# Seven norms of a four-layer kernel, split into two halves of the tokens

## The chip, the cores and the metric

The kernel runs on one core of a Trainium2 chip. The metric is the device time of one execution in microseconds (us), taken as the median of several runs. A separate execution was recorded by the hardware profiler; every time of a single instruction below comes from that one. All times are in us unless marked ns. Engines are named TensorE (PE; PEld its weight loads), VectorE (DVE), ScalarE (ACT), GpSimd (POOL) and SyncE (SP).

## The reference

Input x is 512 tokens of 1024 features, in float32. Four layers follow each other; each is a mixer (an attention) and a convolutional feed-forward of width 2816, each with a norm. The first two layers norm ahead of the mixer and of the feed-forward, the last two behind them:

```
for i in range(2):                     # nsa, then swa
    x = x + mixer_i(rms_norm(x, norm_mix[i]))
    x = x + conv_ffn(rms_norm(x, norm_ffn[i]))
h = rms_norm(x, norm_final)
for i in range(2):                     # diff, then fox
    h = layer_norm(ALPHA * h + mixer_i(h), ln1_g[i], ln1_b[i])
    h = layer_norm(ALPHA * h + conv_ffn_2(h), ln2_g[i], ln2_b[i])
```

A norm works on each token alone: `rms_norm` divides by the root of the mean square over the 1024 features, `layer_norm` first takes the mean away, and adds a bias behind the gain. So a norm needs every feature of a token before it can scale the first one, but nothing of another token.

## The kernel before

**Layout.** Features lie on the 128 partitions and tokens in the columns: x is 8 tiles (KT) of 128 features by 512 tokens, held in SBUF as X for the whole program. Weights stream from HBM in chunks of 512 KB into a ring of four slots (`raw`). GpSimd splits each chunk into a rounded part WH and a remainder WL (L587, L588, L590, 0.29, 1.07 and 2.43, so 3.8 a chunk); the other operand is split alike, into HH and HL for the normed x, GH and GL for the feed-forward's inner tiles. A product of two float32 tiles is then three matmuls of 512 columns: high by high, low by high, high by low (L855 to L857). There are 380 chunks.

**Order.** Each engine has its program written out by hand, and counting semaphores order them against each other. No scheduler moves anything. SyncE fetches chunks in order as slots come free; at the start it also loads x in four transfers of 512 KB (L523), and at the end stores eight tiles of 256 KB (L573).

**Norms.** There are nine, k = 0 to 8. Norms 1 and 3 (LATE) have a treatment of their own. The other seven, 0, 2, 4, 5, 6, 7 and 8, are built alike; 0 to 4 are rms norms, 5 to 8 layer norms, and 8 ends the program. What comes ahead of one is an out projection (norms 5 and 7: the eighth output tile's products are the last) or the second half of a feed-forward's down products (norms 2, 4, 6, 8: eleven chunks into four output tiles, the last two chunks going tile by tile in `down_last`). Each output tile is added to X by VectorE (`residual`, L2654 to L2658). ScalarE squares a tile (L1535), VectorE adds the squares of tiles 1 to 6 into WK[4] (L2128), and in layer norms the tiles themselves into WK[5] (L2123). TensorE sums over the partitions with a matrix of ones: `first_sums` (L899, L901) for the six added tiles, within the last products; then, in `norm`, the last tile and its square (L910, L912). Behind these sums it runs 12 (rms) or 18 (layer norm) products that nobody uses, `keep_busy` (L888). ScalarE makes the row factor with Ln and Exp (L1548 or L1545, L1550). In layer norms VectorE makes the variance (L2140, L2142) and takes the mean from tiles 0 to 3 (L2134), GpSimd from tiles 4 to 7 (`centre_late`, L619). Then tile by tile: VectorE scales (L2177, or L2169 in layer norms), ScalarE rounds into HH (L1561, or L1558 with gain and bias; in layer norms also into X, L1566), and the remainder HL is made by VectorE for even tiles (L2150) and by GpSimd for odd ones (`norm_lo`, L626).

**Behind a norm.** `first_two` takes the next stage's first two chunks together: for each of the eight tiles it waits for HL and makes the three matmuls of either chunk, 48 in all. From the third chunk on the products run chunk by chunk. On GpSimd, in front of norms 2, 4 and 6, `split(done, q["proj_chunk"] + 3)` splits three chunks of the coming mixer, and `norm_lo` follows; in front of norms 5 and 7 `merged` ends with the split of the third gate-and-up chunk, and `norm_lo` follows.

## Time and profile before

| | us |
|---|---|
| median of three runs | 2569.78 |
| the runs | 2565.02, 2569.78, 2570.32 |
| the profiled execution | 2566.58 |
| its span, first to last instruction | 2564.8 |
| TensorE busy in it | 2470.7 |
| GpSimd busy in it | 1801.8 |
| VectorE busy in it | 1338.8 |
| ScalarE busy in it | 801.7 |

The profiled execution stands 3.2 below the median. The span leaves out 1.8 around the first and the last instruction. A matmul of 512 columns is recorded as 0.39 but the next one starts 0.23 later, since matmuls overlap in the array; so gaps of TensorE are best read from the starts in the timeline. The clock column of the table of stretches is the share of TensorE's full clock (2.4 GHz) that was granted: 1.00 or 0.50, which is 1.2 GHz.

### The profile page before, as it was taken

Reading aid. Unit: us, or ns where it says so; the run is one execution under the profiler, and the core shown is the slowest. Engines: PE = TensorE matmul, PEld = TensorE weight load, DVE = VectorE, ACT = ScalarE, POOL = GpSimd, SP = SyncE. Lnnn points to the kernel's source line nnn. Section 1 sums busy time; section 2 is a strip of 40 time slices with the busy share of each in tenths; the row PEclk is TensorE's granted clock in tenths of the full one; section 3 lists DMA queues with packets and bytes.
Section 4 is the critical chain, followed back from the end, with each engine's and each line's share of the span. In section 5 each row is a group of like instructions: output and inputs, shape, how many; then the busy total and the mean of one; then the engine's idle time right before and its main releaser. Section 6 shows DMA issues by size and latency. Waiting matters only on the chain.

```text
span 2564.8 us, 33711 instructions
## 1 busy us (share of the span) xinstructions
PE 2470.7 (96%) x11622; PEld 2047.8 (80%) x11622; DVE 1338.8 (52%) x2225; ACT 801.7 (31%) x1718; POOL 1801.8 (70%) x1589
## 2 busy tenths in 40 slices
PE   9989899999999999999999989999999999999997
PEld 7877778888877788888877767888877887788886
DVE  7777756666126666663178865333116545533312
ACT  3366643111017731110045543111005563311101
POOL 7856677666668876666688987666677658766664
PEclk9999999999999999999999999999999999999999
DMA  4300012322322033323222212323322222223332
GB/s 144 116 24 26 25 37 96 98 93 96 98 82 66 26 107 98 98 92 101 90 83 66 66 50 82 94 94 98 99 90 68 66 75 66 78 95 98 98 98 74
DMA packets 58116, 208.59 MB, mean 81 GB/s; under 512 B 6496, under 2 KB 6752, under 8 KB 58016
## 3 DMA queue, kind: packets, MB, share of 16 engines
q1 hardware_dynamic: 57744, 206.88, 25.1%
q8 instruction: 60, 0.98, 0.2%
q10 hardware_dynamic: 272, 0.39, 0.0%
q14 instruction: 40, 0.33, 0.0%
HBM read 205.09 MB, written 2.16 MB: 81 GB/s over the span
## 4 chain that ended last, share of the span: by engine, by line
PE 53%; POOL 6%; DVE 4%; ACT 2%; issue 1%; DMA 1%; ACTq 0%; DVEq 0%; SPq 0%; POOLq 0%
PE PS L855 17%; PE PS L857 17%; PE PS L856 17%; POOL WL L590 2%; POOL WH L588 1%; DVE PC L2561 1%; PE PS L1240 1%; POOL RQ L653 1%; POOL RQ L646 0%; POOL WH L587 0%; DMA raw<-stream 0%; DVE PS L2107 0%; PE PS L1219 0%; PE PS L1220 0%; PE PS L1265 0%
## 5 line engine op out<-in xcount | busy, mean ns | idle before, releaser
L590 POOL TENSOR_TENSOR WL<-raw,WH 128x1024 fp32r<-128x1024 f32 x380 | 921.5, 2425 | 31.7
L855 PE MATMUL PS<-HH,WH 128*128 128x512 f32 x2272 | 898.1, 395 | 30.8 <-DVE HL L2150 13.9
L857 PE MATMUL PS<-HH,WL 128*128 128x512 f32 x2272 | 889.6, 392 | 0.0
L856 PE MATMUL PS<-HL,WH 128*128 128x512 f32 x2272 | 889.1, 391 | 0.0
L855 PEld LDWEIGHTS PS<-HH,WH 128*128 128x128 f32 x2272 | 429.1, 189 | 129.7 <-issue 26.0
L857 PEld LDWEIGHTS PS<-HH,WL 128*128 128x128 f32 x2272 | 428.9, 189 | 90.8
L856 PEld LDWEIGHTS PS<-HL,WH 128*128 128x128 f32 x2272 | 429.3, 189 | 86.9 <-issue 1.0
L587 POOL TENSOR_TENSOR WH<-raw,SC 128x32 fp32r<-128x32 f32 x380 | 110.2, 290 | 501.0 <-DMA raw<-stream 484.5
L588 POOL TENSOR_SCALAR WH<-raw 128x992 fp32r<-128x992 f32 x380 | 407.2, 1072 | 0.0
L855 PE MATMUL PS<-GH,WH 128*128 (+1 forms) x704 | 275.5, 391 | 0.0
L857 PE MATMUL PS<-GH,WL 128*128 (+1 forms) x704 | 273.9, 389 | 0.0
L856 PE MATMUL PS<-GL,WH 128*128 (+1 forms) x704 | 273.9, 389 | 0.0
L2062 ACT ACTIVATE WK<-PS,PR 128x512 f32<-128x512 f32 x88 | 68.5, 779 | 551.5 <-PE PS L857 313.2
L1535 ACT ACTIVATE WK<-X 128x512 f32<-128x512 f32 x72 | 45.3, 632 | 546.8 <-DVE X L2656 290.5
L2716 DVE TENSOR_TENSOR GL<-WK,GH 128x512 f32 x88 | 153.6, 1746 | 10.8
L856 PEld LDWEIGHTS PS<-GL,WH 128*128 128x128 f32 x704 | 132.2, 188 | 28.3 <-issue 1.0
L855 PEld LDWEIGHTS PS<-GH,WH 128*128 128x128 f32 x704 | 132.2, 188 | 28.1 <-issue 1.0
L857 PEld LDWEIGHTS PS<-GH,WL 128*128 128x128 f32 x704 | 132.2, 188 | 27.5
L2705 DVE SCALAR_TENSOR_TENSOR WK<-PS,PR,WK 128x511 f32<-128x511 f32 x88 | 65.9, 749 | 164.7 <-ACT WK L2062 152.2
L2656 DVE SCALAR_TENSOR_TENSOR X<-X,PS 128x512 f32<-128x512 f32 x32 | 21.9, 684 | 228.4 <-PE PS L857 228.4
L2713 DVE TENSOR_TENSOR WK<-WK,PS 128x512 f32<-128x512 f32 x88 | 60.5, 687 | 141.8 <-PE PS L857 109.5
L2065 ACT ACTIVATE WK<-WK 128x512 f32<-128x512 f32 x88 | 55.7, 633 | 251.5 <-DVE WK L2708 251.5
(350 smaller groups left out, 3357.9 us busy)
## 6 DMA issues: line engine op xcount, KB each, us to landing
raw<-stream SPq DMA_DIRECT2D x380, 512.0 KB, 3.4
X<-x SPq DMA_DIRECT2D x4, 512.0 KB, 5.1
out<-X SPq DMA_DIRECT2D x8, 256.0 KB, 2.1
PR<-params SPq DMA_DIRECT2D x1, 536.0 KB, 8.3
spare_raw_nsa<-stream SPq DMA_DIRECT2D x1, 512.0 KB, 3.5
spare_raw_swa<-stream SPq DMA_DIRECT2D x1, 512.0 KB, 4.4
spare_raw_diff<-stream SPq DMA_DIRECT2D x1, 512.0 KB, 4.5
spare_raw_fox<-stream SPq DMA_DIRECT2D x1, 512.0 KB, 4.4
```

The costliest lines, as they stand in the source:

```text
L587: pool.tensor_tensor(hi[:, 0:32], raw[:, w, 0:32], ones, ALU.mult)
L588: pool.tensor_scalar(hi[:, 32:], raw[:, w, 32:], 1.0, 1.0, ALU.mult, ALU.mult).then_inc(chunk_hi, 1)
L590: pool.tensor_tensor(WL[:, w], raw[:, w], hi.bitcast(F32), ALU.subtract).then_inc(chunk_split, 1)
L855: pe.matmul(to, h, his[k], start=start and k == 0, stop=False)
L856: pe.matmul(to, h, los[k], start=False, stop=False)
L857: last = pe.matmul(to, l, his[k], start=False, stop=stop and k == n_k - 1)
L1535: act.activation(WK[:, t % 2], tile(X, t), ACT.Square, scale=D ** -0.5).then_inc(squared, 1)
L2062: act.activation(WK[:, y], PS[:, 2 * y], ACT.Identity, scale=param("conv", cw + 2), bias=param("conv", cw + 3)).then_inc(conv_first, 1)
L2065: act.activation(WK[:, 2 + y], WK[:, y], ACT.Silu).then_inc(silu_done, 1)
L2705: own.link(dve.scalar_tensor_tensor(out=WK[:, y, 1:S], in0=PS[:, 2 * y, 0:S - 1], scalar=param("conv", cw + 1), in1=WK[:, y, 1:S], op0=ALU ...
L2713: dve.tensor_tensor(WK[:, 4 + y], WK[:, 2 + y], PS[:, 2 * y + 1], ALU.mult).then_inc(gated, 1)
L2716: dve.tensor_tensor(tile(GL, f), WK[:, 4 + y], tile(GH, f).bitcast(F32), ALU.subtract).then_inc(g_ready, 1)
```

## The change

The 512 columns are cut into a left half (columns 0 to 255, z = 0) and a right half (256 to 511, z = 1), and each of the seven norms goes through twice, once for either half, with semaphores for each side.

- **Products ahead of a norm.** The last out tile (norms 5, 7), the last down chunk (norms 2, 4) or the last two (norms 6, 8; HALVED_CHUNKS) are multiplied for the left columns and then for the right ones, each matmul 256 wide: 24 matmuls of 512 per tail tile or chunk become 48 of 256. The right products into a bank wait until VectorE has read the left half of the same bank.
- **Residuals, squares, additions** go by halves from tile TAIL[k] on.
- **Sums.** `norm_sums(k, 0)` stands among the right products, `norm_sums(k, 1)` among the first products of the next stage, ahead of the left tile that `sums_ahead` names (4 at norm 0, 2 at norms 2, 4 and 6, 0 at norms 5 and 7). `keep_busy` is gone at all these norms.
- **First two chunks.** `first_two_halved` takes all left tiles 0 to 7, then all right ones.
- **Tiles.** POOL_TILES lists the tiles whose HL GpSimd makes on either side, and, in layer norms, also X: L724 is that product with gain and bias. In rms norms 2 and 4 these are all odd ones on the left and tiles 1 and 3 on the right.
- **GpSimd's splits.** Ahead of norms 2, 4 and 6 it splits two chunks, and the third behind the whole norm; at norm 0 it splits three chunks first.
- **Both ends.** x comes in as eight transfers of 256 KB, the right halves and the parameters behind the first chunk of weights, and goes out as sixteen of 128 KB.

```diff
...
+WHOLE = tuple(k for k in range(9) if k not in LATE)
+TAIL = {0: 0, 2: 4, 4: 4, 5: 7, 6: 4, 7: 7, 8: 4}
+ODD = (1, 3, 5, 7)
+POOL_TILES = {0: ((), ODD), 2: (ODD, (1, 3)), 4: (ODD, (1, 3)), 5: (ODD, ODD), 6: (ODD, (1, 3)), 7: (ODD, ODD), 8: (ODD, ODD),
+              1: ((), ()), 3: ((), ())}
+SUMS_BANK = {k: (4, 6 if k in (5, 7) else 0) for k in WHOLE}
+MEANS_BANK = {k: (5, 7 if k in (5, 7) else 1) for k in WHOLE}
+RIGHT_OUT_BANK = 3
+HALVED_CHUNKS = {2: 1, 4: 1, 6: 2, 8: 2}
...
+            def load_x(z):
+
+                for j in range(KT // 2):
+                    to = X[:, 2 * j * S:2 * (j + 1) * S].rearrange("p (t c) -> p t c", c=S)[:, :, z * HALF:(z + 1) * HALF]
+                    src = x_in[:, 2 * j * S:2 * (j + 1) * S].rearrange("p (t c) -> p t c", c=S)[:, :, z * HALF:(z + 1) * HALF]
+                    sp.dma_start(to, src).then_inc(x_landed[z][j], 16)
+
+            load_x(0)
             for c in range(SLOTS):
                 sp.dma_start(raw[:, c], stream[place_in_stream(c, layers)]).then_inc(raw_landed[c], 16)
+                if c == 0:
+                    sp.dma_start(PR[:], params).then_inc(params_landed, 16)
+                    load_x(1)
...
-            for t in range(KT):
-                sp.wait_ge(normed, 3 * KT + t + 1)
-                sp.dma_start(out[:, t * S:(t + 1) * S], tile(X, t)).then_inc(out_landed, 16)
-            sp.wait_ge(out_landed, 16 * KT)
+            for z in range(2):
+                for t in range(KT):
+                    wait_kept(sp, 8, t, z)
+                    sp.dma_start(out[:, t * S + z * HALF:t * S + (z + 1) * HALF], part_of(X, t, z)).then_inc(out_landed, 16)
+            sp.wait_ge(out_landed, 16 * 2 * KT)
...
+            def centre(k, z):
+
+                pool.wait_ge(mean_kept[z], k - 4)
+                for t in range(CENTRED_BY_DVE, KT):
+                    pool.tensor_tensor(part_of(X, t, z), part_of(X, t, z), work(4, z), ALU.add).then_inc(centred_pool[z], 1)
+
+            def norm_tiles(k, z):
+
+                kind, gain, bias = NORMS[k]
+                for t in POOL_TILES[k][z]:
+                    if kind == "ln":
+                        pool.wait_ge(scaled_x[z], KT * whole_norms(k) + t + 1)
+                        pool.tensor_scalar(part_of(X, t, z), work(t % 4, z), param("norms", gain * KT + t),
+                                           param("norms", bias * KT + t), ALU.mult, ALU.add).then_inc(normed[z][1], 1)
+                    if k == 8:
+                        continue
+                    if kind == "ln":
+                        wait_kept(pool, k, t, z)
+                    pool.wait_ge(h_hi[z], hi_count(k, t, z))
+                    pool.tensor_tensor(part_of(HL, t, z), normalised(k, t, z), part_of(HH, t, z).bitcast(F32), ALU.subtract
+                                       ).then_inc(h_lo[z][1], 1)
+
+            def norm_rest(k):
+
+                for z in range(2):
+                    if NORMS[k][0] == "ln":
+                        centre(k, z)
+                    norm_tiles(k, z)
...
                 if n == 0:
-                    split(0, 2)
-                    norm_lo(0, (1, 3))
-                    split(2, 3)
-                    norm_lo(0, (5, 7))
+                    split(0, 3)
+                    norm_rest(0)
                 else:
-                    split(done, q["proj_chunk"] + 3)
-                    norm_lo(2 * n)
+                    split(done, q["proj_chunk"] + 2)
+                    norm_rest(2 * n)
+                    split(q["proj_chunk"] + 2, q["proj_chunk"] + 3)
                 done = q["gu_chunk"] + 3
...
+            def halves_of(c, k_norm, banks, k, z, ys=(0, 1)):
+
+                wait_lo(pe, k_norm, k, z)
+                for y in ys:
+                    last = products((c + y) % SLOTS, bank_part(banks[y], z), [part_of(HH, k, z)], [part_of(HL, k, z)], 1,
+                                    k == 0, k == CT - 1, k)
+                    if k == CT - 1 and z == 1:
+                        last.then_inc(chunk_used, 1)
+
+            def first_two_halved(c, k_norm, banks, sums_ahead):
+
+                if k_norm == 0:
+                    pe.wait_ge(chunk_split, c + 1)
+                    for k in range(4):
+                        halves_of(c, k_norm, banks, k, 0, (0,))
+                    pe.wait_ge(chunk_split, c + 2)
+                    for k in range(4):
+                        halves_of(c, k_norm, banks, k, 0, (1,))
+                else:
+                    pe.wait_ge(chunk_split, c + 2)
+                for k in range(4 if k_norm == 0 else 0, CT):
+                    if k == sums_ahead:
+                        norm_sums(k_norm, 1)
+                    halves_of(c, k_norm, banks, k, 0)
+                for k in range(CT):
+                    halves_of(c, k_norm, banks, k, 1)
...
+            def norm_sums(k, z):
+
+                if TAIL[k] < KT - 1:
+                    first_sums(k, z)
+                if NORMS[k][0] == "ln":
+                    pe.wait_ge(x_updated[z], updates_count(k, KT - 1, z))
+                    pe.matmul(bank_part(MEANS_BANK[k][z], z), ONE_F[:], part_of(X, KT - 1, z), start=False, stop=True
+                              ).then_inc(means_ready[z], 1)
+                pe.wait_ge(squared[z], squares_count(k, KT - 1, z))
+                pe.matmul(bank_part(SUMS_BANK[k][z], z), ONE_F[:], work(1, z), start=False, stop=True
+                          ).then_inc(summed[z], 1)
...
-                if 0 < k < 8:
-                    keep_busy(0, 18 if ln else 12)
...
+                        k_norm = 2 * n + 1
+                        for z in range(2):
+                            bank = RIGHT_OUT_BANK if z else out_bank(q["kind"], t)
+                            for k in range(KT):
+                                if k == 6 - 6 * z:
+                                    first_sums(k_norm, z)
+                                if z == 1 and k == 3:
+                                    norm_sums(k_norm, 0)
+                                last = products((c + t) % SLOTS, bank_part(bank, z), [part_of(HH, k, z)], [part_of(HL, k, z)], 1,
+                                                k == 0, k == KT - 1, k)
+                            last.then_inc(chunk_used if z else tail_done[0], 1)
...
+                    def down_halved(chunks):
+
+                        k_norm = 2 * n + 2
+                        pe.wait_ge(chunk_split, c + chunks[-1] + 1)
+                        for z in range(2):
+                            for m in range(4):
+                                if z == 1:
+                                    pe.wait_ge(x_updated[0], updates_count(k_norm, 4 + m, 0))
+                                for kk in chunks:
+                                    for k2 in range(2):
+                                        f = 2 * kk + k2
+                                        last = products((c + kk) % SLOTS, bank_part(b0 + m, z), [part_of(GH, f, z)],
+                                                        [part_of(GL, f, z)], 1, False, kk == chunks[-1] and k2 == 1, 4 * k2 + m,
+                                                        z == 1)
+                                    if z == 1 and m == 3:
+                                        last.then_inc(chunk_used, 1)
+                                if z == 0 or m < 3:
+                                    last.then_inc(tail_done[z], 1)
+                                if z == 1 and m == 0:
+                                    norm_sums(k_norm, 0)
...
+                        halved = HALVED_CHUNKS[2 * n + 2]
+                        for kk in range(per_half - 2, per_half - halved):
+                            down(kk, 0, False, False)
+                        down_halved(range(per_half - halved, per_half))
...
+                elif tail == 4:
+                    square(k, 4, 1)
+                    if ln:
+                        means(k, 0)
+                        square(k, 5, 1)
+                    row_factor(k, 0)
+                    if not ln:
+                        square(k, 5, 1)
+                    norm_tiles(k, 0, 0, 2)
+                    square(k, 6, 1)
+                    square(k, 7, 1)
+                    norm_tiles(k, 0, 2, 4 if ln else 6)
+                    if ln:
+                        means(k, 1)
+                        norm_tiles(k, 0, 4, 6)
+                else:
+                    means(k, 0)
+                    row_factor(k, 0)
+                    square(k, 7, 1)
+                    norm_tiles(k, 0, 0, 4)
+                    means(k, 1)
+                    norm_tiles(k, 0, 4, 6)
+                row_factor(k, 1)
+                norm_tiles(k, 0, 6, KT)
+                norm_tiles(k, 1, 0, KT)
...
+                add(4, 0)
+                if ln:
+                    accumulate(k, 4, 0)
+                    add(5, 0)
+                    accumulate(k, 5, 0)
+                    add(6, 0)
+                    accumulate(k, 6, 0)
+                    add(7, 0)
+                    add(4, 1)
+                    accumulate(k, 4, 1)
+                    add(5, 1)
+                    variance(k, 0)
+                    centre(k, 0, 0)
+                    centre(k, 1, 0)
+                    add(6, 1)
+                else:
+                    add(5, 0)
+                    accumulate(k, 4, 0)
+                    add(6, 0)
+                    accumulate(k, 5, 0)
+                    add(7, 0)
+                    accumulate(k, 6, 0)
+                    add(4, 1)
+                    add(5, 1)
+                    accumulate(k, 4, 1)
+                    add(6, 1)
+                norm_tiles(k, 0, 0, 2)
+                accumulate(k, 5, 1)
+                add(7, 1)
+                accumulate(k, 6, 1)
+                norm_tiles(k, 0, 2, 6)
+                if ln:
+                    variance(k, 1)
+                    centre(k, 0, 1)
+                    centre(k, 1, 1)
+                norm_tiles(k, 0, 6)
+                norm_tiles(k, 1)
...
```

On VectorE, at the end of the first feed-forward's down products and in norm 2 behind them (X<-X,PS is a residual, WK<-WK an addition of squares, WK<-X,PR,PS the scaling), before:

```order
L2658 TENSOR_TENSOR X<-X,PS 128x512
L2128 TENSOR_TENSOR WK<-WK 128x512
L2658 TENSOR_TENSOR X<-X,PS 128x512
L2177 SCALAR_TENSOR_TENSOR WK<-X,PR,PS 128x512 x2
L2150 TENSOR_TENSOR HL<-WK,HH 128x512
```

and after, from the last left residual on:

```order
L2908 TENSOR_TENSOR X<-X,PS 128x256
L2366 TENSOR_TENSOR WK<-WK 128x256
L2908 TENSOR_TENSOR X<-X,PS 128x256 x2
L2366 TENSOR_TENSOR WK<-WK 128x256
L2908 TENSOR_TENSOR X<-X,PS 128x256
L2418 SCALAR_TENSOR_TENSOR WK<-X,PR,PS 128x256 x2
L2389 TENSOR_TENSOR HL<-WK,HH 128x256
L2366 TENSOR_TENSOR WK<-WK 128x256
L2908 TENSOR_TENSOR X<-X,PS 128x256
L2366 TENSOR_TENSOR WK<-WK 128x256
L2418 SCALAR_TENSOR_TENSOR WK<-X,PR,PS 128x256 x2
L2389 TENSOR_TENSOR HL<-WK,HH 128x256
```

The scaling of the left tiles 0 and 1 now stands between right residuals, and the last right residual and its additions behind the first left remainder.

On GpSimd at norm 2, the splits of the mixer's chunks (WH, WL) and the remainders of the norm (HL), before:

```order
L587 TENSOR_TENSOR WH<-raw,SC 128x32
L588 TENSOR_SCALAR WH<-raw 128x992
L590 TENSOR_TENSOR WL<-raw,WH 128x1024
L626 TENSOR_TENSOR HL<-WK,HH 128x512 x4
L587 TENSOR_TENSOR WH<-raw,SC 128x32
```

and after:

```order
L688 TENSOR_TENSOR WL<-raw,WH 128x1024
L731 TENSOR_TENSOR HL<-WK,HH 128x256 x6
L685 TENSOR_TENSOR WH<-raw,SC 128x32
L686 TENSOR_SCALAR WH<-raw 128x992
L688 TENSOR_TENSOR WL<-raw,WH 128x1024
```

The split behind the six half remainders is the third chunk's, which stood ahead of the four whole ones.

On GpSimd at norm 5 (X<-X,WK centres, X<-WK,PR is x with gain and bias), before:

```order
L587 TENSOR_TENSOR WH<-raw,SC 128x32
L588 TENSOR_SCALAR WH<-raw 128x992
L590 TENSOR_TENSOR WL<-raw,WH 128x1024
L619 TENSOR_TENSOR X<-X,WK 128x512 x4
L626 TENSOR_TENSOR HL<-X,HH 128x512 x4
```

and after, the start of the left half:

```order
L685 TENSOR_TENSOR WH<-raw,SC 128x32
L686 TENSOR_SCALAR WH<-raw 128x992
L688 TENSOR_TENSOR WL<-raw,WH 128x1024
L716 TENSOR_TENSOR X<-X,WK 128x256 x4
L724 TENSOR_SCALAR X<-WK,PR 128x256
L731 TENSOR_TENSOR HL<-X,HH 128x256
```

The pair of L724 and L731 follows three more times, and then the right half goes the same way, from L716 on.

## Rows read from the trace of the kernel before

**Rows 1.** Page, part 1: busy time (share of the span) and instructions of each engine.
```profile
PE 2470.7 (96%) x11622; PEld 2047.8 (80%) x11622; DVE 1338.8 (52%) x2225; ACT 801.7 (31%) x1718; POOL 1801.8 (70%) x1589
```

**Rows 2.** Waits of TensorE: us in total, times, longest.
```profile
PE PS L855 <- DVE HL L2150: 13.9, 6, 3.4
```

**Rows 3.** Timeline of TensorE, norm 2 (start, us, engine line, out<-in, [idle<-releaser]).
```profile
753.52 0.39 PE L857 MATMUL PS<-GH,WL 128*128 128x512 f32 x1
754.04 1.13 PE L901 MATMUL PS<-WK,ONE_F 128*128 128x512 f32 x2
...
755.47 0.40 PE L857 MATMUL PS<-GH,WL 128*128 128x512 f32 x1
...
762.11 0.47 PE L855 MATMUL PS<-HH,WH 128*128 128x512 f32 x1 [1.59 <-DVE HL L2150]
```

**Rows 4.** Timeline of TensorE, norm 5: last product, first product.
```profile
1544.89 0.40 PE L857 MATMUL PS<-HH,WL 128*128 128x512 f32 x1
...
1554.24 0.47 PE L855 MATMUL PS<-HH,WH 128*128 128x512 f32 x1 [3.06 <-DVE HL L2150]
```

**Rows 5.** Timeline of TensorE, norm 6: last product, first product.
```profile
1917.02 0.40 PE L857 MATMUL PS<-GH,WL 128*128 128x512 f32 x1
...
1926.67 0.62 PE L855 MATMUL PS<-HH,WH 128*128 128x512 f32 x1 [3.36 <-DVE HL L2150]
```

**Rows 6.** Stretches: PE, PEld, DVE, ACT, POOL busy; granted clock, DMA share, GB/s.
```profile
1551.30:1554.70 3.40, 0.46 (x2) 0.44 (x3) 3.40 (x7) 2.93 (x4) 2.09 (x2) 1.00 0.00 0
1554.80:1558.10 3.30, 3.30 (x9) 2.57 (x8) 2.91 (x5) 3.30 (x5) 1.60 (x2) 0.50 0.00 0
757.80:762.10 4.30, 2.72 (x14) 2.14 (x13) 2.24 (x4) 2.55 (x4) 2.71 (x3) 1.00 0.18 71
```

**Rows 7.** Timeline of TensorE and ScalarE, end of the kernel.
```profile
2548.04 0.40 PE L857 MATMUL PS<-GH,WL 128*128 128x512 f32 x1
...
2557.26 4.34 ACT L1566 ACTIVATE X<-WK,PR 128x512 f32<-128x512 f32 x6 [0.38 <-DVE WK L2169]
```

**Rows 8.** Groups by line and shape: busy, mean ns of one, idle before.
```profile
L2373 DVE TENSOR_TENSOR GTL<-PS,GTH 128x512 fp32r<-128x512 f32 x80 | 52.9, 687 | 15.1 <-ACT GTH L1703 14.0
L2373 DVE TENSOR_TENSOR GTL<-PS,GTH 128x256 fp32r<-128x256 f32 x32 | 13.4, 419 | 2.1 <-ACT GTH L1703 2.1
...
L1703 ACT ACTIVATE GTH<-PS 128x512 fp32r<-128x512 f32 x80 | 44.3, 596 | 20.1 <-PE PS L1038 19.4
L1558 ACT ACTIVATE HH<-WK,PR 128x512 fp32r<-128x512 f32 x24 | 19.2, 801 | 0.0
L1703 ACT ACTIVATE GTH<-PS 128x256 fp32r<-128x256 f32 x32 | 12.2, 383 | 19.2 <-PE PS L1038 19.2
...
L748 POOL TENSOR_SCALAR GP<-GP,RR 128x256 f32<-128x256 f32 x56 | 26.4, 478 | 0.0
L756 POOL TENSOR_TENSOR CS<-CS,CF 128x256 f32<-128x256 f32 x8 | 5.3, 663 | 28.7 <-DVE CF L2360 28.6
```

**Rows 9.** Timeline of TensorE, products of 256 columns in attention.
```profile
853.20 0.28 PE L1053 MATMUL PS<-GTH,GV 128*128 128x256 f32 x1
...
853.79 0.28 PE L1055 MATMUL PS<-GTL,GV 128*128 128x256 f32 x1
```

**Rows 10.** Timeline of GpSimd and VectorE, norm 0.
```profile
23.50 2.40 POOL L590 TENSOR_TENSOR WL<-raw,WH 128x1024 fp32r<-128x1024 f32 x1
...
23.89 2.56 DVE L2150 TENSOR_TENSOR HL<-WK,HH 128x512 fp32r<-128x512 f32 x1
```

**Rows 11.** Timeline of GpSimd, norms 5 and 6.
```profile
1545.79 2.36 POOL L590 TENSOR_TENSOR WL<-raw,WH 128x1024 fp32r<-128x1024 f32 x1
1548.40 1.29 POOL L619 TENSOR_TENSOR X<-X,WK 128x512 f32<-128x512 f32 x1 [0.24 <-ACT WK L1543]
...
1909.49 2.72 POOL L590 TENSOR_TENSOR WL<-raw,WH 128x1024 fp32r<-128x1024 f32 x1
```

**Rows 12.** Timeline of TensorE, norm 0: first product.
```profile
18.59 0.59 PE L855 MATMUL PS<-HH,WH 128*128 128x512 f32 x1 [1.28 <-DVE HL L2150]
```

More of the change, by code:

```diff
@@ L2674, in out_project @@
                             late_lo(2 * n + 1, h)
+                    bank = out_bank(q["kind"], t)
+                    if not late and t == OUT_TILES - 1:
+                        dve.wait_ge(tail_done[0], tails_count(2 * n + 1, t))
+                        residual(n, q, bank, t, 0)
+                        continue
                     if t == SPARE_TILE:
```

496 lines of the change are left out of this document (287 added, 209 removed).

## The prediction

> **What bounds the kernel now.** I read the engines' busy times first. TensorE is busy for 96% of the span [rows 1], so only the 4% in which it does no products can be won, and whatever the change adds to its work is paid in full. The list of who waited for whom comes next: the six waits of the first product behind a norm (norms 0, 2, 4, 5, 6, 7) for a remainder from VectorE come to 13.9 [rows 2]. They lie in one gap per norm, and the timeline of TensorE shows its whole size. At norm 2 the last product of the feed-forward is issued at 755.47 and the next useful one at 762.11 [rows 3], 6.64 apart where products stand 0.23 apart: 6.4 lost, filled in part with 12 idle products that keep the clock up. At norm 5 it is 1544.89 to 1554.24, 9.1 lost [rows 4], at norm 6 1917.02 to 1926.67, 9.4 [rows 5]. Norm 4 repeats norm 2, norm 7 repeats norm 5.
>
> The table of stretches adds the clock: in 1551.3 to 1554.7 TensorE is busy for 0.46 of 3.4, and the next 3.3 run at a granted 0.50, the 1.2 GHz level; at norm 2, busy for 2.72 of 4.3, the clock stays at 1.00 [rows 6]. Norms 5, 6 and 7 each have one such stretch, at 1.65 of lost products. At the end the last product is issued at 2548.04, the last tile leaves ScalarE at 2561.6, and 3.2 of output follow up to 2564.8 [rows 7].
>
> **What a half costs.** From 512 to 256 columns a VectorE subtraction goes from 0.69 to 0.42, a ScalarE copy from 0.60 to 0.38; a GpSimd sum of two half tiles takes 0.66, a GpSimd product by a factor 0.48 [rows 8]. By the same 0.21 less, ScalarE's 0.80 with a gain [rows 8] becomes 0.59. Six products of 256 columns stand 0.118 apart [rows 9]; two halves then cost 0.236 for 0.2275, so 480 halved products (six first pairs of 48, 192 in the tails) cost 4.1 in all. A sum inside the tail adds 1.28 with its wait (753.52 to 755.47, less three products); its two passes show 1.13, of which the next product overlaps a part [rows 3]; I count 0.9 for a sum of 512 columns, 0.43 for a half.
>
> **Norms 2 and 4.** Count from s, the start of the last chunk of weights, now the halved one: 755.70 (755.47 and one product) less 24 products (5.46) less the 1.28, so 748.96 [rows 3]. The left products end at s+2.83, their last residual and square at s+4.3. VectorE, in its new order, adds the left squares by s+4.2; TensorE, after one right group (s+3.54), waits 0.7, makes both left sums by s+5.1, and goes on with three right groups up to s+7.24. ScalarE makes the row factor (0.48 and 0.39, by the same reduction) by s+6.25. But in VectorE's row three pieces of the right half stand ahead of the first scaling, the last behind the third right group: s+7.25. Scaling 0.48, rounding 0.42, remainder 0.42 and hops: first product at s+8.65 = 757.6, against 762.11. The 16 half tiles are 11.3 of products, the right sums 0.86, and I count 0.8 of waits for odd tiles. The pair ends at s+21.6 = 770.6 against 773.1 (762.11 and 48 products): 2.5 gained.
>
> Against it stands an instruction that moved. GpSimd's split of the third chunk (1.3 of rounding, then 2.4 for the remainder, as the ones in [rows 11]) lay beside the row factor; it now runs behind the right tile 3, about s+17.3 to s+21. While GpSimd holds a split of 2.40, a VectorE instruction with two inputs in SBUF does not run: the remainder started at 23.89 took 2.56 [rows 10] instead of 0.69. The last right remainders would come out about 1.3 late: 1.2 gained. I take the middle, 1.85 each.
>
> The Trainium skill speaks against the change here (GPSIMD Engine Reference, section 1, Specifications): GpSimd's way into SBUF is shared with VectorE and contends with VectorE instructions that have two SBUF inputs. The trace agrees, 2.56 for 0.69. By the rule alone I would take the lower end, 1.2.
>
> **Norms 5 and 7.** GpSimd, not TensorE, sets these. It is still splitting weights when the norm begins, up to 1548.15 [rows 11], so its first centring comes at 1548.2 as before (1548.40), whatever the left half gained. The first left product can go at about 1549 to 1550. Then GpSimd centres four left tiles (4 of 0.66), and makes x (0.48) and remainder (0.66) of each odd one; the same again on the right. That is 8 of 0.65 and 8 of 1.15, 14.4 in a row: 1562.6, and 0.71 for the last six products: 1563.3. Before, the pair ended at 1554.24 + 48 of 0.2275 + 1.65 = 1566.8. Gained 3.5. If each of the eight even remainders of VectorE (0.42) pushes itself between two of GpSimd's, 3.4 go again: 0.1. Middle 1.8 each.
>
> **Norm 6.** Two chunks are halved, from 1904.3 (1917.25 less 48 products and 2.0 for two sums). GpSimd's split from 1909.49 on [rows 11] holds the left additions back to 1912.2, so the left sums end at s+8.9 to 10, the first left product goes at s+14.8 to 15.9 (1919.1 to 1920.2, against 1926.67). After that ScalarE (0.49 to 0.98 a tile, with the right row factor between) and GpSimd (right centring ahead of right tile 1) starve TensorE by some 5.5: end at s+32.5 to 35, before s+35. Gained 0 to 2.5, I take 1.3.
>
> **Both ends.** Norm 0: the left half of x is half the bytes ahead of the first weights, the halved chain is about 1 shorter, and the sums, behind 36 warming products, come 2 sooner; the splits then fall on the right additions. The first product, 18.59 before [rows 12], comes 1 to 3 earlier; I take 2. Norm 8: the right row factor comes at about s+20.3 of 2535.4, the last tile at 2558.8 instead of 2561.6, if GpSimd and the clock don't hold it; 1.1 to 2.8, I take 2. The 16 output transfers of half the size hide behind the tiles as the 8 did.
>
> **The sum.** 2 x 1.85 + 2 x 1.8 + 1.3 + 2 + 2 = 12.6; by the lower ends 4.7, by the upper 20.3. The extra 4.1 of halved products is within these. The profiled execution took 2566.6, span 2564.8, and stands 3.2 below the median of 2569.8. So 2554.0 for its like, and **2557** for the median.
>
> **Rivals.** All on the median.
> 1. Forecast, 4.7 to 20.3 gained, 2549.5 to 2565: 62%.
> 2. The whole gap closes: the left chain hides behind the right products, and GpSimd and VectorE don't hold each other. For it: VectorE's 32 subtractions of 256 columns average 0.42 [rows 8] beside a GpSimd that is busy for 70% of the span [rows 1]. Then norms 2 and 4 keep only sums and halves, 5 each, norms 5 to 7 lose no clock and gain 6 to 8; with the ends some 34, 2536; down from 20 gained. 12%.
> 3. Nothing: the shared way into SBUF [rows 10] eats the gain, since every even remainder and every addition of a half tile waits for a GpSimd instruction to end. Each norm ends where it did, within 5: 2565 to 2574. 16%. The rule of the Trainium skill above would end here.
> 4. Slower, by the clock: the idle products are gone, and TensorE gets six products of 0.71 per 1.15 to 1.8 of GpSimd's pace. If a stretch busy for half its time falls to the 1.2 GHz level as the one of 0.46 in 3.4 did, a half tile takes 1.28, sixteen take 20.5, and the pairs end at 778.1 (5.0 late, norms 2 and 4), 1569.5 (2.7 late, norms 5 and 7) and about 1.3 late (norm 6): 16.7 lost, 4 kept at the ends: 2582. It decides the sign from about 1 late per norm on. The stretch of 2.72 in 4.3 at full clock [rows 6] speaks against it. 10%.
>
> **How the numbers follow.** 0.2%, 5.1 here, is about what a measurement of this kernel can tell from no change. Faster: rivals 1 (but its last 0.4) and 2, 72%. Same: 17%. Slower: 11%. The range reaches from 2544, leaving out the larger part of rival 2 (9%), to 2572, leaving out rival 4 and the outer part of 3 (11%).
>
> **What would show it.** In the new profile: the first product of norm 2 near s+8.65 and of norm 5 near 11 to 12 after the last tile's start; VectorE's remainders of 256 columns at 0.42, and where they take over 1, a GpSimd instruction beside them; waits of the products for GpSimd's HL in norms 5 to 7; no wait of the third tile's products for its split; granted clock 1.00 behind norms 5 to 7. The forecast is wrong if the pairs start early and end where they did (rival 3), or if the stretch behind a norm shows 0.50 twice (rival 4).

## The result, and the profile after

The changed kernel takes 2580.27 (median of five runs, 2579.14 to 2592.64), the kernel before 2568.49 in the same comparison (2565.02 to 2570.32). The ratio is 1.0057, 95% interval 1.0040 to 1.0074: slower by 11.8, where I had forecast 2557. The profiled execution took 2579.14 with a span of 2577.3, against 2566.58 and 2564.8.

The page's busy times, and the waits of TensorE (in total, times, longest), after the change:

```profile
PE 2473.2 (96%) x12068; PEld 2075.2 (81%) x12068; DVE 1356.4 (53%) x2381; ACT 814.4 (32%) x1816; POOL 1818.5 (71%) x1649
```

```profile
PE PS L966 <- DVE HL L2389: 17.6, 18, 1.6
...
PE PS L966 <- POOL HL L731: 8.2, 5, 1.7
...
PE PS L1133 <- DVE MQ L2502: 3.3, 1, 3.3
...
PE PS L966 <- issue: 3.2, 1, 3.2
...
PE PS L966 <- DVE MQ L2719: 2.9, 1, 2.9
```

TensorE's own work grew by only 2.5 against [rows 1]. The six waits for HL of [rows 2], 13.9 with a longest of 3.4, became 18 of 1.6 at most: the one large gap is gone, as intended, though in total they are 17.6. The waits for HL from GpSimd grew (one of 0.4 before), and there are three single ones of about 3, all of which stand *behind* a norm: the first at norm 2 (1.7 before), the second, put down to "issue", at norm 4, where ScalarE empties a bank only behind a piece that waits 5.87 for VectorE, the third at norm 6.

To place the loss I matched each useful product of TensorE with the same product before, and read how much later it starts. The pair is 48 products of 512 columns, halved after the change; at norms 5 to 7 the third chunk's first product stands for its end.

| norm | later on arrival | first product, later | pair's end, later | later once its waits are over | cost (+) or gain (-) |
|---|---|---|---|---|---|
| 0 | 0 | -1.2 | 5.5 | 5.7, 4.8 at norm 2 | +5 |
| 2 | 4.8 | 0.1 | 3.5 | 7.9, back to 5.4 within 6 | +0.6 |
| 4 | 5.4 | 0.6 | 4.1 | 8.8, back to 5.7 in its layer | +0.3 |
| 5 | 5.7 | 1.8 | 5.9 | 5.9 | +0.2 |
| 6 | 5.9 | -1.0 | 6.8 | 11.3 | +5.4 |
| 7 | 11.3 | 7.0 | 12.5 | 12.6 | +1.2 |
| 8 | 12.6 | | | 12.5 (end) | 0 |

Measured from its arrival, the first product came earlier than before at every norm, by 1.2 to 7; and two norms, 0 and 6, lost 10 of the 12.5. At the other five the start's gain was given back.

The clock is a small part of it. From the end of norm 0 to the last products, the records of the granted clock show 0.50 for 41.0 before and for 47.8 after: 6.8 more, worth about 3.4 of products.

**Norm 0.** The rows of GpSimd, VectorE, ScalarE and TensorE, in order of time:

```profile
17.08 2.40 POOL L688 TENSOR_TENSOR WL<-raw,WH 128x1024 fp32r<-128x1024 f32 x1
17.41 0.55 PE L966 MATMUL PS<-HH,WH 128*128 128x256 f32 x1 [1.55 <-DVE HL L2389]
17.58 2.18 DVE L2389 TENSOR_TENSOR HL<-WK,HH 128x256 fp32r<-128x256 f32 x1
20.07 3.53 DVE L2389 TENSOR_TENSOR HL<-WK,HH 128x256 fp32r<-128x256 f32 x2
20.92 2.40 POOL L688 TENSOR_TENSOR WL<-raw,WH 128x1024 fp32r<-128x1024 f32 x1
23.53 1.47 DVE L2366 TENSOR_TENSOR WK<-WK 128x256 f32<-128x256 f32 x3
23.66 0.58 PE L966 MATMUL PS<-HH,WH 128*128 128x256 f32 x1 [1.49 <-DVE HL L2389]
26.88 0.59 PE L1039 MATMUL PS<-WK,ONE_F 128*128 128x256 f32 x2
27.95 0.48 ACT L1716 ACTIVATE WK<-PS,SC 128x256 f32<-128x256 f32 x1 [1.71 <-PE PS L1050]
37.09 0.28 PE L968 MATMUL PS<-HH,WL 128*128 128x256 f32 x1
```

A left remainder that needs 0.42 took 2.18 under one split, and two took 3.53 (1.04 and 2.57) under the next. TensorE waits 1.49 for the last of them (23.66). The right sums (L1039, 26.88) stand on TensorE behind the left products of four tiles. VectorE's additions for the right half, which come behind the remainders too, end at 25.00 and are not what the sums wait for. ScalarE waits for these sums, so the right row factor comes at 27.95 and the pair's last product at 37.09, instead of 31.63. Up to the sums the products of 256 columns start 0.21 apart, behind them 0.12, so about 2.3 goes at half the rate; before, nine products of 512 columns start 0.43 apart instead of 0.23, which costs 1.7.

**Norm 2.** TensorE, GpSimd, VectorE, and behind them one stretch (PE, PEld, DVE, ACT, POOL busy; granted clock, DMA share, GB/s):

```profile
762.17 0.36 PE L966 MATMUL PS<-HH,WH 128*128 128x256 f32 x1 [1.19 <-DVE HL L2389]
772.23 2.42 POOL L688 TENSOR_TENSOR WL<-raw,WH 128x1024 fp32r<-128x1024 f32 x1
772.73 2.58 DVE L2389 TENSOR_TENSOR HL<-WK,HH 128x256 fp32r<-128x256 f32 x2
776.28 2.38 POOL L688 TENSOR_TENSOR WL<-raw,WH 128x1024 fp32r<-128x1024 f32 x1
776.51 2.17 DVE L2656 TENSOR_SCALAR SC<-PR 128x16 f32<-128x16 f32 x1
792.03 0.55 PE L1133 MATMUL PS<-GKH,MQ 128*128 128x256 f32 x1 [3.26 <-DVE MQ L2502]
```

```profile
791.30:794.60 3.30, 2.57 (x10) 2.50 (x11) 2.62 (x9) 1.05 (x3) 2.56 (x3) 0.50 0.09 36
```

The third chunk's split, now behind the norm, lies on VectorE's last right remainders. VectorE is done with the norm at 775.31, 7.2 later than before (768.11), while TensorE ends its pair 3.5 later. Before, VectorE then had 3.92 to wait for ScalarE. Now the fourth chunk's split falls on its next small product (L2656), which takes 2.17 (0.18 before) and ends at 778.68, where ScalarE's piece was ready at 777.05. The products of the next stage then wait 3.26 for VectorE (1.71 before), and 6.8 at a granted 0.50, the 1.2 GHz level, follow. No run takes this second collision away by itself; in the run with the third split ahead (below) the small product takes 0.18, and that wait is 2.28.

**Norm 6** in the same way, with the stretches behind its late product:

```profile
1942.17 2.43 POOL L688 TENSOR_TENSOR WL<-raw,WH 128x1024 fp32r<-128x1024 f32 x1
1942.53 2.35 DVE L2389 TENSOR_TENSOR HL<-X,HH 128x256 fp32r<-128x256 f32 x1 [0.17 <-ACT HH L1731]
1945.15 0.91 DVE L2704 MEMSET MKL<- 64x1024 f32 x1 [0.27 <-issue]
...
1950.99 0.91 DVE L2710 MEMSET MQ<- 2x1024 f32 x1 [0.25 <-issue]
...
1954.22 0.69 DVE L2719 SCALAR_TENSOR_TENSOR MQ<-PS,MQ 64x512 fp32r<-64x512 f32 x1
1954.97 0.60 PE L966 MATMUL PS<-HH,WH 128*128 128x512 f32 x1 [2.90 <-DVE MQ L2719]
```

```profile
1951.60:1955.00 3.40, 0.49 (x4) 0.07 (x2) 3.27 (x6) 1.86 (x4) 3.32 (x4) 1.00 0.43 154
1955.20:1958.60 3.40, 3.40 (x9) 2.62 (x9) 3.33 (x3) 1.56 (x3) 3.40 (x3) 0.50 0.03 7
```

Before, VectorE's row of the same place, and the stretch behind the pair's first product, read:

```profile
1935.33 0.91 DVE L2455 MEMSET MKL<- 64x1024 f32 x1 [0.27 <-issue]
...
1943.79 0.69 DVE L2470 SCALAR_TENSOR_TENSOR MQ<-PS,MQ 64x512 fp32r<-64x512 f32 x1
```

```profile
1926.90:1930.20 3.30, 3.30 (x9) 2.53 (x9) 2.90 (x6) 3.04 (x5) 1.29 (x2) 0.50 0.00 0
```

The work behind the norm is the same and nearly as long (9.8 for 9.2): six memsets, then four short pieces up to MQ. Its end was 1944.48 before, and the fourth chunk's first product, which waits for it, could go at 1944.96 (24 products behind 1939.50): 0.5 to spare. VectorE's end is now 10.4 later and the product begins 9.9 later, of which 5.9 were there on arrival: VectorE is 4.5 late by the norm, 0.5 of it was to spare, and the product is 3.9 late. Of these 0.9 are there at the pair's end, the rest is in the wait of 2.90. A stretch at 0.50 follows; before, one as long stood within the pair, so here the clock moved its cost and did not add to it.

**Norm 5.** GpSimd's row, and two of TensorE's products:

```profile
1554.30 2.98 POOL L716 TENSOR_TENSOR X<-X,WK 128x256 f32<-128x256 f32 x4
...
1563.12 3.01 POOL L716 TENSOR_TENSOR X<-X,WK 128x256 f32<-128x256 f32 x4
...
1571.00 0.74 POOL L731 TENSOR_TENSOR HL<-X,HH 128x256 fp32r<-128x256 f32 x1
```

```profile
1556.05 0.39 PE L966 MATMUL PS<-HH,WH 128*128 128x256 f32 x1 [0.94 <-DVE HL L2389]
...
1558.74 0.39 PE L966 MATMUL PS<-HH,WH 128*128 128x256 f32 x1 [1.72 <-POOL HL L731]
```

GpSimd works from 1554.30 to 1571.73, 17.4, with one pause of 0.25. The first product comes 3.9 earlier than before, measured from the norm's arrival, and the pair ends where it did.

**Norm 8.** The right sums, centring and tiles:

```profile
2564.00 0.70 PE L1037 MATMUL PS<-WK,ONE_F 128*128 128x256 f32 x2 [2.38 <-DVE WK L2350]
```

```profile
2568.93 2.77 POOL L716 TENSOR_TENSOR X<-X,WK 128x256 f32<-128x256 f32 x4
2571.69 2.33 POOL L724 TENSOR_SCALAR X<-WK,PR 128x256 f32<-128x256 f32 x4
```

```profile
2572.27 1.08 DVE L2407 TENSOR_TENSOR WK<-X,PS 128x256 f32<-128x256 f32 x3 [1.65 <-POOL X L724]
```

The right sums wait 2.38 for VectorE's additions, GpSimd centres four right tiles and makes four more in a row, and VectorE's last scalings wait for GpSimd. The end gains nothing.

### The profile page after: what moved, and what is told of

Read it like the earlier page. It is cut to its first block, busy times and chain, and to the rows that moved or that the text cites. A ratio compares the mean times of both kernels' runs of the same rounds, so it can differ in the third digit from the quotient of the medians.

```text
span 2577.3 us, 35060 instructions
## 1 busy us (share of the span) xinstructions
PE 2473.2 (96%) x12068; PEld 2075.2 (81%) x12068; DVE 1356.4 (53%) x2381; ACT 814.4 (32%) x1816; POOL 1818.5 (71%) x1649
## 4 chain that ended last, share of the span: by engine, by line
PE 53%; POOL 5%; DVE 4%; ACT 2%; issue 1%; DMA 0%; POOLq 0%; DVEq 0%; SPq 0%
PE PS L966 17%; PE PS L968 17%; PE PS L967 17%; POOL WL L688 2%; POOL WH L686 1%; DVE PC L2810 1%; PE PS L1377 1%; ACT HH L1731 1%; DVE PS L2333 0%; PE PS L1356 0%; POOL RQ L765 0%; PE PS L1357 0%; DMA raw<-stream 0%; PE PS L1402 0%; PE PS L1401 0%
## 5 line engine op out<-in xcount | busy, mean ns | idle before, releaser
L966 PE MATMUL PS<-HH,WH 128*128 128x512 f32 (+1 forms) x2384 | 923.9, 388 | 48.6 <-DVE HL L2389 17.6
L968 PE MATMUL PS<-HH,WL 128*128 128x512 f32 (+1 forms) x2384 | 911.0, 382 | 0.0
L967 PE MATMUL PS<-HL,WH 128*128 128x512 f32 (+1 forms) x2384 | 910.5, 382 | 0.0
L966 PEld LDWEIGHTS PS<-HH,WH 128*128 128x128 f32 x2384 | 452.9, 190 | 146.1 <-issue 20.4
L968 PEld LDWEIGHTS PS<-HH,WL 128*128 128x128 f32 x2384 | 452.8, 190 | 86.5
L967 PEld LDWEIGHTS PS<-HL,WH 128*128 128x128 f32 x2384 | 453.5, 190 | 82.9 <-issue 0.5
L966 PE MATMUL PS<-GH,WH 128*128 (+2 forms) x752 | 283.1, 376 | 0.0
L967 PE MATMUL PS<-GL,WH 128*128 (+2 forms) x752 | 282.3, 375 | 0.0
L968 PE MATMUL PS<-GH,WL 128*128 (+2 forms) x752 | 282.3, 375 | 0.0
L1697 ACT ACTIVATE WK<-X 128x256 f32<-128x256 f32 (+1 forms) x98 | 49.9, 517 | 539.3 <-DVE X L2906 280.4
```

What stands on the lines that cost most here:

```text
L966: pe.matmul(to, h, his[k], start=start and k == 0, stop=False, skip_group_check=halved)
L967: pe.matmul(to, h, los[k], start=False, stop=False, skip_group_check=halved)
L968: last = pe.matmul(to, l, his[k], start=False, stop=stop and k == n_k - 1, skip_group_check=halved)
L1697: act.activation(work(t % 2, z), part_of(X, t, z), ACT.Square, scale=D ** -0.5).then_inc(squared[z or 0], 1)
```

## The experiments

**The theory (A)**: norms 0 and 6 pay for everything, and both by the same mechanism. Cut into halves, VectorE has no gaps left, so each split of GpSimd (2.4) falls on one of its instructions, and the lateness shows where TensorE next waits for VectorE. **Rivals**: B, the removed idle products, through the clock; C, the halves in themselves, at every norm. In the kernels below, HALVED names the norms that go by halves; the rest are as in the kernel before, x's transfers at norm 0 among it. Ratios are to the kernel before, measured beside each run; its median was 2565.93 to 2568.49 in these five comparisons, so a difference to the kernel after, 2580.27, is good to about 2.

**Norm 0 whole again, from the kernel after.**
```diff
-WHOLE = tuple(k for k in range(9) if k not in LATE)
+HALVED = (2, 4, 5, 6, 7, 8)
```


> The changed kernel, but norm 0 and the loading of x as before; the other six norms by halves. Theory A (two places pay: norm 0, where GpSimd's three splits hold VectorE's halves, and norm 6): the lateness of 5.7 that the trace shows behind norm 0, 4.8 of it still there at norm 2, goes: 2575.3, within 1. Theory B (the cost is spread over all norms, by the halved products and the missing idle products): about a seventh goes, 2578.6.


2576.18, ratio 1.0035 [1.0023, 1.0046] to the kernel before: 4.1 back. Products reach norm 2 by 5.0 earlier than after the change; the trace shows that difference from 37.8 on. The run puts back the loading of x together with the norm, so the two aren't separated.

**Norm 6 whole again.**
```diff
+HALVED = (0, 2, 4, 5, 7, 8)
```


> The changed kernel, but norm 6 as before. Theory A: the 4.8 to 5.3 that TensorE loses between the drift of 5.9 ahead of norm 6 and of 11.3 behind it go: 2575.2, within 1. Theory B: a seventh goes, 2578.6. If the loss there only came from an earlier delay, nothing goes: 2580.


2575.13, 1.0034 [1.0020, 1.0048]: 5.1 back, as A has it. Norm 6 whole has its idle products again, so this run alone doesn't rule out B; the one with four memsets moved (below) does that for most of it.

**The third split ahead of norms 2, 4 and 6 again.** Is the split's new place behind the norm the fault?
```diff
-                    split(done, q["proj_chunk"] + 2)
+                    split(done, q["proj_chunk"] + 3)
                     norm_rest(2 * n)
-                    split(q["proj_chunk"] + 2, q["proj_chunk"] + 3)
```


> The changed kernel with GpSimd's split of the third chunk ahead of norms 2, 4 and 6, as before the change. Theory A (VectorE ends the norm late, because this split holds its last right remainder for 2.2, and what is queued behind it on VectorE makes TensorE wait): the remainder takes 0.42 again, VectorE ends about 2 earlier at each, norm 4 and norm 6 give back about 2 each, norm 2 about 1.5: 2575. Rival C (the split only holds other halves, ahead of the left row factor or of the centring): 2579 to 2582.


2590.34, 1.0087 [1.0070, 1.0104]: missed, 10 slower than after. The rows of GpSimd and TensorE at norm 6:

```profile
1931.45 0.42 POOL L712 TENSOR_TENSOR WH<-raw,SC 128x32 fp32r<-128x32 f32 x1 [8.67 <-DMA raw<-stream]
```

```profile
1939.78 0.58 PE L1017 MATMUL PS<-HH,WH 128*128 128x256 f32 x1 [8.25 <-POOL HL L771]
```

The third chunk's slot in the ring is free only when the halved down chunks are done, and the two of norm 6 end together, late. GpSimd, ahead of its left centring, waits 8.67 for the transfer. At norms 2 and 4 the *fourth* chunk's split lands on the last right remainder instead (2.20 again). So the split was rightly moved for norm 6, and its place alone is not the cause.

**VectorE late in the kernel before.** If lateness behind a norm is what costs, four more memsets there (4.6) must cost it too, without any half.
```diff
+                    for _ in range(2):
+                        own.link(dve.memset(MKL[HD:P, :, 0].bitcast(F32), 0.0))
+                        own.link(dve.memset(MKL[0:HD, :, 1].bitcast(F32), 0.0))
```


> The kernel before, with four more memsets of 64 by 1024 on VectorE (about 1.15 each with the gap, 4.6) behind norms 4 and 6, in the place where two stand already; nothing else changed. Theory A (VectorE's work behind a norm has less than 1 to spare before TensorE waits for it): norm 6 loses about 4, norm 4 about 3 of which some is made up within the layer: 2573 to 2576. Rival D (VectorE, busy for half the time, has room for it): 2568.5, no change.


2576.65, 1.0034 [1.0021, 1.0047]: 10.7 slower. TensorE at norm 6:

```profile
1956.17 0.79 PE L855 MATMUL PS<-HH,WH 128*128 128x512 f32 x1 [4.01 <-DVE MQ L2473]
```

The products behind it are 13.4 later than before, after 6.9 on arrival: 4.7 of VectorE cost 6.5, of which 4.2 are there at this product's start and the rest comes with 6.8 at 0.50. Norm 4 costs 2.4 in this trace. Another 3.5 arises between 798 and 882, where nothing was edited, so some 9 of the 10.7 is the edit's (8.7 by the ratio).

**Four of norm 6's six memsets ahead of it**, into the gap where VectorE waits for the down products; once in the kernel after, once in the kernel before as a control.
```diff
+            def pad_early(n, q):
+                if n + 1 < len(layers) and layers[n + 1]["kind"] == "fox":
+                    dve.wait_ge(chunk_used, q["dn_chunk"] + DN_CHUNKS // 2 + 8)
+                    dve.memset(MQ1[HD:P, :, 0].bitcast(F32), 0.0)
+                    own.link(dve.memset(MQ1[0:HD, :, 1].bitcast(F32), 0.0))
+                    dve.memset(MQ1[HD:HD + 2, :, 0].bitcast(F32), 1.0)
+                    dve.memset(MQ1[0:2, :, 1].bitcast(F32), 1.0)
```


> The changed kernel, but four of the six memsets that VectorE makes behind norm 6 (those into the second operand of the last layer's queries, 1.16 each with the gap) go ahead of the norm, into the second half of the down products, where VectorE waits for 48 in one piece. Theory A (what the norm costs at 6 is that VectorE ends it some 4 later, and the fox layer's first work queues behind that): the wait of 2.9 for VectorE in the fourth chunk and the half-clock stretch behind it go, 4 to 5 come back: 2575.5 to 2576.5. If the split that holds the last right remainder is what counts, whatever is queued behind: no change, 2580.

> The kernel before with the same four memsets moved ahead of norm 6: the control. Theory A: nothing waits for them there (VectorE's remainder for the fourth chunk is out at 1944.48, the chunk starts at about 1944.9), so no change within 0.5. If they were on the path in the kernel before too: up to 4.6 faster.


After: 2576.24, 1.0033 [1.0020, 1.0046], 4.0 back, with norm 6 still halved; across norm 6 its products run 4.7 closer to the kernel before than after's did (3.8 later than after's ahead of it, 0.9 earlier behind). Before: 2567.56, 0.9999 [0.9989, 1.0008], nothing. Both as A has it: the same four instructions are worth 4.0 where VectorE is late, and nothing where it has 0.5 to spare.

**Norm 0: the third split behind the norm.**
```diff
-                        split(0, 3)
+                        split(0, 2)
                         norm_rest(0)
+                        split(2, 3)
```


> The changed kernel, but at norm 0 GpSimd splits the third chunk behind the norm, not ahead of it. Theory A (the splits hold VectorE's left remainders and right additions): the remainder of 2.57 at 21.04 takes 0.5, the right additions come 2.5 to 3 earlier, and so does the end of the first pair, from 37.1 to about 34.4; the third chunk's products then wait for their split, so the total gains 0.5 to 2: 2578.5 to 2580. If the order of ScalarE and TensorE sets the right half: the pair ends at 37 as now and the total is 0 to 2 worse.


2582.83, 1.0063 [1.0047, 1.0078]: not better. VectorE in norm 0:

```profile
16.21 2.18 DVE L2560 TENSOR_TENSOR HL<-WK,HH 128x256 fp32r<-128x256 f32 x1
18.32 0.47 DVE L2589 SCALAR_TENSOR_TENSOR WK<-X,PR,PS 128x256 f32<-128x256 f32 x1
18.70 0.41 DVE L2560 TENSOR_TENSOR HL<-WK,HH 128x256 fp32r<-128x256 f32 x1
...
19.61 1.48 DVE L2486 TENSOR_TENSOR WK<-WK 128x256 f32<-128x256 f32 x3
```

One cause of the late right half is confirmed: without the split over it the remainder takes 0.41, and the pair ends 2.5 earlier, net of an earlier start of this run. From its first product to its last the pair took 13.0 before and 19.7 after, so 2.5 of 6.6 is shown to be this split's; what the second chunk's split (2.18 here too) and the halves themselves take of the rest isn't separated. The third chunk's split now ends at 36.1, and the products wait for that. I had expected some 2 in the whole.

**Halves at norms 2 and 4 alone**, with the third split ahead and all right odd tiles by GpSimd; the second kernel adds 12 idle products ahead of the first left one.
```diff
+HALVED = (2, 4)
```
```diff
+                    keep_busy(7, 12)
                     pe.wait_ge(chunk_split, c + 2)
```


> A version meant to beat both: only norms 2 and 4 by halves, the others as before; there the third chunk is split ahead of the norm, as before, and GpSimd makes all four odd remainders on the right too, so that VectorE has fewer of them. Theory A: VectorE ends these norms about 2 earlier than in the changed kernel, the pairs keep the 1.1 to 1.3 that they gain there or a little more: 2562 to 2565. If the split ahead holds the left half as it did in the third run (its first product came 1.7 later): 2565 to 2569, the time of before.

> The version with norms 2 and 4 by halves of the run before, with 12 idle products of 384 columns put back on TensorE ahead of the first left product (its trace shows a gap of 2.3 there at norm 2 and a stretch of 3.4 at the 1.2 GHz level behind it, 1.7 of lost products). If the missing idle products cost that stretch: the clock stays at 1.00 behind both norms, norm 2 keeps 2 of what its first product comes earlier, 2564 to 2566. If not: 2568, as without them.


Without idle products 2568.30, 0.9999 [0.9990, 1.0008]; with them 2564.44, 0.9988 [0.9979, 0.9997]. The stretches around and behind norm 2's first product, without and with:

```profile
756.90:760.20 3.30, 1.41 (x10) 1.35 (x11) 3.21 (x10) 1.53 (x4) 0.92 (x1) 1.00 0.55 164
760.20:763.60 3.40, 3.40 (x14) 3.02 (x13) 2.86 (x8) 2.60 (x7) 1.46 (x2) 0.50 0.00 0
```

```profile
756.90:760.20 3.30, 3.10 (x20) 2.72 (x19) 3.21 (x8) 1.52 (x4) 1.19 (x2) 1.00 0.48 159
760.20:763.60 3.40, 3.40 (x26) 3.21 (x27) 3.21 (x9) 2.36 (x8) 1.43 (x2) 1.00 0.02 5
```

With 3.10 of 3.30 busy the clock stays at 1.00 here, with 1.41 it falls, and 14 matmuls run in 3.4 where 26 could. At the end of the pair the second kernel is 1.1 ahead of the first by this, but at the next wait for VectorE (787) the two are level again, within 0.3. The 3.7 between their traces arises between 798 and 882, in code that neither edit touches and where the first is at 0.50 for 10.2, the second for 3.4. So the 3.9 between the medians isn't shown to be the idle products' gain. The second kernel is 2.7 under the kernel before by the median and 1.4 by the fastest run of each (2563.36 and 2564.75): small, and not settled.

**No idle products in the kernel before**: what the clock is worth there.
```diff
-                    keep_busy(0, 18 if ln else 12)
```


> The kernel before without the idle products at norms 2, 4, 5, 6 and 7 and nothing else changed (they feed nothing). Clock theory: norms 2 and 4 get a stretch of 3.4 at the 1.2 GHz level behind them, as norms 5, 6 and 7 have it already: 1.7 each, 2571. If the clock does not hang on them: 2567.5.


2571.28, 1.0014 [1.0005, 1.0024]: 4.1 slower. Norm 2, to be held against the 1.00 of [rows 6]:

```profile
762.10:765.50 3.40, 0.86 (x2) 0.80 (x3) 3.11 (x5) 1.80 (x4) 1.97 (x2) 0.50 0.00 0
765.50:768.90 3.40, 3.40 (x9) 2.63 (x9) 3.32 (x6) 2.20 (x4) 1.87 (x3) 0.50 0.00 0
```

In its trace norms 2 and 4 lose 2.0 and 1.9 so. So B is real in the kernel before, and of the size of 4 for the whole kernel. It isn't where after loses: norm 0 had no idle products behind its sums before either, and most of norm 6's loss goes with four memsets moved, without any idle product.

**Norms 0 and 6 whole together.**
```diff
+HALVED = (2, 4, 5, 7, 8)
```


> The changed kernel with norms 0 and 6 as before, the other five by halves. Theory A (those two places pay nearly all of it, each for itself): the 4.1 and 5.1 of the two undone alone add up, 2571, and what is left over the kernel before, about 3, is norms 7 (1.2 in the trace), 2, 4 and 5 (0.3 to 0.6 each). If the two hang together: 2575 or 2567.


2567.44, 1.0003 [0.9993, 1.0012]: all of it back, a little more than 4.1 and 5.1 together (2571 by their sum). C falls: five norms by halves cost and bring nothing that this interval, -1.8 to 3.1, would show.

**Idle products behind the pairs of norms 2, 4 and 6** in the kernel after.
```diff
+                if k_norm > 0:
+                    keep_busy(BUSY_BANK, 12)
```


> The kernel after, with 12 idle products of 384 columns between the halved first pair and the third chunk at norms 2, 4 and 6, where TensorE waits 3.26, 3.23 and 2.90 for a late VectorE and then runs at a granted 0.50 for 6.8, 3.4 and 3.4. Theory A (the loss behind the pair is VectorE's lateness and, on top of it, the clock that falls in the wait): the waits stay, the stretches at 0.50 behind them go, worth up to half of 13.6, so 3 to 6 come back: 2574 to 2577. Rival B (the removed idle products are the whole cause): over 8 back, under 2572. Rival C (the stretches at 0.50 would only come at another place): within 2 of 2580.3.


2588.07, 1.0074 [1.0061, 1.0088]: missed, 7.8 slower than after. It decides little in the total: most of the loss, 7.1, arises near 100, in code that was not touched (last section). At norms 2 and 6 I had put them one to three chunks ahead of the wait, where they only push TensorE back (1.4 at norm 2). At norm 4 they stand directly ahead of the wait, and the clock stays at 1.00: the products behind it are at most 1.8 later than on arrival, where after's are up to 3.4. By norm 5 it is 1.1 against after's 0.3, so nothing of that is kept.

## Why the prediction was wrong

**The two terms with the wrong sign.** *Norm 0* stood at 2 gained and lost 5. The first product came 1.2 earlier, inside the 1 to 3 I gave. The step that failed is the half sentence "the splits then fall on the right additions": I gave it no price, and it names the wrong pieces. They fell on left remainders (2.18, 1.04 and 2.57 for 0.42 each). TensorE waits for those, and its sums for the right half, so the whole right half, stand behind the left products that need them. 2.5 of that is shown by a run. *Norm 6* stood at 1.3 gained, with 0 as its worst, and lost 5.4. My bound "before s+35" was for the end of the pair, and the pair itself ended only 0.7 to 0.9 late. The rest came from a step that was missing: what VectorE does next, and by when it is wanted. Its slack of 0.5 stood in the trace of before.

**Norms 2 and 4.** The first product was forecast at s+8.65. Here s is 753.82, the norm's start (the last chunk's first halved product), so 762.47; it came at 762.17. The pair gained 1.3 each, at the lower end of 1.2 to 2.5, where the collision that I had priced puts it. But the term ended at the pair. VectorE's lead over it was 4.7 at norm 4 (1296.39 against 1301.14) and is 1.1 now, so the next wait and a stretch at 0.50 took 1.3 back and 0.3 to 0.6 more.

**Norms 5 and 7.** Mechanism right, size wrong: GpSimd sets these. I counted 14.4 in a row or 17.8 with VectorE in between; it was 17.4. L716 took 0.74 for 0.66, and each pair of L724 and L731 1.35 to 1.59 for 1.15. That is rival 3's price, nothing gained, for 5; norm 7 lost 1.2.

**Norm 8** gained 0 of 2: "if GpSimd and the clock don't hold it" was the condition, and GpSimd held it.

**The rivals.** Rival 3's time, nothing gained, describes five norms of seven; its mechanism, that every half remainder waits for GpSimd, does not: outside a split they take 0.42. Rival 4's time, 2582, is near the measured one, but not by its steps: the halves of norms 2, 4 and 6 ran at 1.00, norms 5 and 7 show one stretch of 3.4 at 0.50 each as before, and what is new at norms 2 and 4 lies behind late VectorE work. Its other half, that idle products are worth time, is borne out in the kernel before (4.1 slower without them), not in the halved ones.

**The sum.** Forecast were 12.6 gained, and the trace lost 12.5. Of the 25 between, norm 0 makes 7, norm 6 6.7, norms 5 and 7 together 5, norms 2 and 4 together 4.6, norm 8 2. At norm 0 a price was missing; at norms 2, 4 and 6 each term ended at the pair, as if TensorE were free from there on.

**The shared way into SBUF.** The Trainium skill (GPSIMD Engine Reference, section 1, Specifications) says that GpSimd's way contends with VectorE instructions that have two inputs in SBUF. The rows agree, with numbers that this section doesn't give: an instruction of 0.42 begun within a split ended 0.3 behind it, after 2.18, 2.57 and 2.35. I had priced it at norms 2 and 4 and for norm 6's left additions; at norm 0 I named it without a price, and at norm 6 I left out the last right remainder.

**What stays open.** The runs settle the two places, and at norm 6 the lateness. At norm 0 they settle 2.5 of the 6.6 by which the pair takes longer. How much of a single norm's cost is the wait and how much the clock behind it isn't separated by a run; by the sums above the clock can be worth some 4 of the 12.5 (3.4 behind norm 0, 0.6 in it). Between 9.2 for the two single norms and 12.8 for both stand 3.6, which no run explains. In the traces the kernel with both whole reaches norm 2 by 1.5 earlier than the one with norm 0 whole, through a layer that no edit touched, so such shifts make up at least a part.

## What to carry to other kernels

Cutting a norm into halves brings its first product forward, but the work that TensorE waits for next is the whole norm's and what stands behind it on each engine: read there, ahead of the change, how much each engine has to spare (0.5 here), and price the change against that. Halves also fill an engine's gaps, and a long instruction of another engine that used to fall into a gap then falls on work; count those collisions one by one, in the order of the engine that is held. Idle products were worth 4 where they stood in the kernel before; ahead of a wait in the halved kernels they kept the clock up, but a layer later nothing of that was left. So judge them by the time of the whole kernel, not by the clock of one stretch.

## What the runs showed of the hardware that I had not expected

A difference of 0.57 in the landing of one chunk stands at the head of a loss of 7.1; this is read from two traces, not tested. The kernel after, and the same code in the run with idle products behind the pairs, differ at about 60 by when a chunk lands, so when GpSimd's split begins. After, and then the other run:

```profile
59.22 2.40 POOL L688 TENSOR_TENSOR WL<-raw,WH 128x1024 fp32r<-128x1024 f32 x1
...
60.27 3.99 DVE L2517 TENSOR_TENSOR BLL<-O,BLH 64x512 fp32r<-64x512 f32 x4
```

```profile
59.79 2.40 POOL L689 TENSOR_TENSOR WL<-raw,WH 128x1024 fp32r<-128x1024 f32 x1
...
60.16 5.40 DVE L2522 TENSOR_TENSOR BLL<-O,BLH 64x512 fp32r<-64x512 f32 x4
```

The same four subtractions take 3.99 or 5.40. The next instructions of VectorE then meet the following splits, and are 4.4 later by 98; TensorE waits for them, falls to a granted 0.50 for 6.8, and is 7.1 later from there on. So a time in this kernel can move by several us through code that an edit doesn't touch, and only matching the same instruction in two traces shows where. The stretch from 798 to 882 is another such place: four memsets added or moved elsewhere, or norms 2 and 4 by halves without idle products, and 3.5 to 3.7 are lost there against the kernel before; with the idle products at norms 2 and 4, nothing is.

A second one: a stretch at 0.50 of 3.4 costs about 1.7, and such stretches come and go at places that an edit doesn't touch. Near 860 to 880 the kernel before has two of them, the kernel after one.
